# Both halves of x side by side in the array for the q, zp and zn products

## The diff under test

For the q, zp and zn chunks, `xo` now lies in pairs, (row, high or low). A matmul loads 64 prompt rows, high and low beside each other, as 128 columns of the array, and passes w high and then w low: two matmuls per k tile instead of three. The bank then holds 128 rows, two of each prompt row, and the halo row isn't computed. The turn is a matmul with a constant that adds the two rows of a pair. The sample row is multiplied in fp32 by VectorE, one 128x512 multiply-add per k tile into `zs`, ahead of the unit's low split; TensorE sums it over the partitions with a column of ones when the chunk is turned. The other products (u, gn, ga) read `xo` through a view with a stride of two.

```diff
--- before.py
+++ after.py
@@ -59,7 +59,9 @@
 
 
 K_ID, K_QPOS, K_PIDX, K_HALO, K_GRP, K_CEND, K_RCNT = 0, 128, 129, 130, 131, 139, 155
-NCONST = 155 + 4 * OWN
+K_PAIR = 155 + 4 * OWN
+K_ONE = K_PAIR + NR
+NCONST = K_ONE + 1
 
 R, H = 5, 3
 R_LATE = 9
@@ -138,6 +140,7 @@
 
 PARTS = {"q": 4, "gn": 1, "u": 4, "zp": 4, "zn": 4, "ga": 4, "gb": 4, "a": 2, "b": 2, "out": 4}
 CHUNK = 512
+TWIN = {(kind, c) for kind in ("q", "zp", "zn") for c in range(2)}
 
 OUT_PART = [divmod(j, 4) for j in range(12)]
 OUT_PART[3:5] = OUT_PART[4:2:-1]
@@ -147,6 +150,15 @@
 TURN = 2
 TURN_AT = {SLOT[u] + TURN: (m, u) for m, u in enumerate(TURNED)}
 CHUNK_NO = {(u[0], u[1] // PARTS[u[0]]): m for m, u in enumerate(TURNED)}
+
+TWINS = [(u[0], u[1] // PARTS[u[0]]) for u in TURNED if (u[0], u[1] // PARTS[u[0]]) in TWIN]
+TWIN_NO = {c: n for n, c in enumerate(TWINS)}
+
+
+def chunk_of(u):
+
+    return (u[0], u[1] // PARTS.get(u[0], 1))
+
 
 A0 = CHUNK_NO[("a", 0)]
 BANK = [4 + m % 2 if m < A0 else 4 + (m - A0 + A0 % 2) % 4 for m in range(len(TURNED))]
@@ -221,7 +233,7 @@
 
         raw7, = overlay(("raw7", [P, UNIT], F32))
         raw7_r, = overlay(("raw7_r", [P, UNIT], F32R))
-        xo = sb("xo", [P, KD, 2, NX], F32R)
+        xo_pairs = sb("xo_pairs", [P, KD, NX, 2], F32R)
         qT, zp, zn, ga = sb("qT", [P, NH, NR]), sb("zp", [P, 8, NR]), sb("zn", [P, 8, NR]), sb("ga", [P, 16, NR])
         uT, pa, pb_ = sb("uT", [P, 8, NX]), sb("pa", [P, 2, NX]), sb("pb_", [P, 2, NX])
         mp = sb("mp", [P, 8, NR])
@@ -238,11 +250,14 @@
         cmask, cm01 = sb("cmask", [P, PBLK]), sb("cm01", [P, PBLK])
         pcs8, pcg8, mk, sc32 = sb("pcs8", [8, NBLK]), sb("pcg8", [8, NBLK]), sb("mk", [8, NSEL]), sb("sc32", [8, NSEL])
         pcs, pns = sb("pcs", [NBLK, 8]), sb("pns", [1, 16])
-        nat = sb("nat", [NX, 2, CHUNK])
+        nat = sb("nat", [P, 2, CHUNK])
+        xs = sb("xs", [P, KD])
 
         pb = [ctx.enter_context(nc.psum_tensor(f"bank{i}", [P, 512], F32)) for i in range(8)]
         ident = cst[:, K_ID:K_ID + P]
         S8 = S8_all[0:8, :]
+        zs = ga[:, :, :].rearrange("p (b c) r -> p b (c r)", b=2)[:, :, 0:CHUNK]
+        xo = xo_pairs[:, :, :, :].rearrange("p k r s -> p k s r")
         mS = prob[:, :, 0:4 * NR].rearrange("p b (t r) -> p b t r", t=4)
 
         flat_hid = hid[:, :, :, :].rearrange("p h g n -> p (h g n)")
@@ -260,6 +275,7 @@
         hi_done, lo_done, unit_used = sem("hi_done"), sem("lo_done"), sem("unit_used")
         kv_a, kv_b = sem("kv_a"), sem("kv_b")
         nat_done, turned, posted = sem("nat_done"), sem("turned"), sem("posted")
+        z_done = sem("z_done")
 
         const_in, page_in, idx_ready = sem("const_in"), sem("page_in"), sem("idx_ready")
         out_done, u_out = sem("out_done"), sem("u_out")
@@ -504,6 +520,18 @@
                     last = pe.matmul(out, x[:, k, 0, rows], low[:, cs], start=False, stop=(k == kt - 1))
                 last.then_inc(unit_used, 1)
 
+            def twin_product(u, bank):
+
+                high, low = high_of(u), low_of(u)
+                part, kt = u[1] % PARTS[u[0]], 4 * PARTS[u[0]]
+                pe.wait_ge(lo_done, SPLIT_NO[u] + 1)
+                for kk in range(4):
+                    k, cs = part * 4 + kk, slice(kk * CHUNK, (kk + 1) * CHUNK)
+                    rows = xo_pairs[:, k, HALO:HALO + OWN, :].rearrange("p r s -> p (r s)")
+                    pe.matmul(bank[:, :], rows, high[:, cs], start=(k == 0), stop=False)
+                    last = pe.matmul(bank[:, :], rows, low[:, cs], start=False, stop=(k == kt - 1))
+                last.then_inc(unit_used, 1)
+
             def last_product(u):
 
                 tile, k0, n = FIN[u[1]]
@@ -523,6 +551,16 @@
                 pe.wait_ge(nat_done, m + 1)
                 if m == 0:
                     pe.wait_ge(const_in, 96)
+                if chunk_of(u) in TWIN_NO:
+                    c = TWIN_NO[chunk_of(u)]
+                    pe.wait_ge(z_done, c + 1)
+                    for i in range(4):
+                        out = pb[BANK[m]][:, i * NR:(i + 1) * NR]
+                        pe.matmul(out, nat[:, m % 2, i * P:(i + 1) * P], cst[:, K_PAIR:K_PAIR + NR], start=True, stop=False)
+                        last = pe.matmul(out[:, S_COL:NR], zs[:, c % 2, i * P:(i + 1) * P], cst[:, K_ONE:K_ONE + 1],
+                                         start=False, stop=True)
+                    last.then_inc(turned, 1)
+                    return
                 for i in range(tiles):
                     last = pe.transpose(pb[BANK[m]][0:width, i * n:(i + 1) * n], nat[0:n, m % 2, i * width:(i + 1) * width],
                                         ident[0:n, 0:n])
@@ -755,7 +793,10 @@
                         pe.wait_ge(yl_done, 1)
                     if kind == "b" and j == 0:
                         pe.wait_ge(ol_done, 1)
-                    product(u, *rows_of.get(kind, (xo, kept)), pb[BANK[m]])
+                    if chunk_of(u) in TWIN_NO:
+                        twin_product(u, pb[BANK[m]])
+                    else:
+                        product(u, *rows_of.get(kind, (xo, kept)), pb[BANK[m]])
 
 
         @block.scalar
@@ -790,7 +831,7 @@
             def keep_chunk(u):
 
                 m = CHUNK_NO[(u[0], u[1] // PARTS[u[0]])]
-                n, width = (NX if u[0] == "u" else NR), (GATES if u[0] == "gn" else CHUNK)
+                n, width = (NX if u[0] == "u" else P if chunk_of(u) in TWIN_NO else NR), (GATES if u[0] == "gn" else CHUNK)
                 used(act, u)
                 if m >= 2:
                     act.wait_ge(turned, m - 1)
@@ -920,9 +961,31 @@
         def _(dve):
             stt = dve.scalar_tensor_tensor
 
+            def sample_product(u, r):
+
+                part, c = u[1] % PARTS[u[0]], TWIN_NO[chunk_of(u)]
+                z = zs[:, c % 2, :]
+                slot_in(dve, u)
+                if part == 0 and c >= 2:
+                    dve.wait_ge(turned, CHUNK_NO[TWINS[c - 2]] + 1)
+                for kk in range(4):
+                    w, k = r[:, kk * CHUNK:(kk + 1) * CHUNK], 4 * part + kk
+                    if k == 0:
+                        last = dve.tensor_scalar(z, w, xs[:, 0:1], None, ALU.mult)
+                    else:
+                        last = stt(z, w, xs[:, k:k + 1], z, ALU.mult, ALU.add)
+                    if k == 4 * PARTS[u[0]] - 1:
+                        last.then_inc(z_done, 1)
+                    dve.drain()
+
             def split_lo(u):
                 r, h, lo = parts(u)
+                if chunk_of(u) in TWIN_NO:
+                    sample_product(u, r)
                 dve.wait_ge(hi_done, SPLIT_NO[u] + 1)
+                if u[0] == "xo":
+                    dve.tensor_copy(xs[:, :].unsqueeze(2), r[:, :, NX - 1:NX])
+                    dve.drain()
                 dve.tensor_tensor(lo, r, h.bitcast(F32), ALU.subtract).then_inc(lo_done, 1)
 
             def keep_kv(t):
@@ -1306,6 +1369,8 @@
     k[:, K_HALO] = float(c > 0)
     k[0:8, K_GRP:K_GRP + 8] = np.kron(np.eye(NKV), np.ones((G, G)))
     k[:, K_CEND:K_CEND + PBLK] = order[CB - 1::CB]
+    k[:, K_PAIR + 1:K_PAIR + 1 + OWN] = np.repeat(np.eye(OWN), 2, axis=0)
+    k[:, K_ONE] = 1.0
     for g, w in enumerate(POOL_W):
         k[:, K_RCNT + g * OWN:K_RCNT + (g + 1) * OWN] = 1.0 / np.minimum(OWN * c + np.arange(OWN) + 1, w)
     return k
```

## The computation

```
h = x @ w_in + b_in                      # fp32, x (rows, 2048)
u, z_pool, q, kv, g_nsa, z_nsa, g_mrg = split(h)
...
a = (y_pool * silu(z_pool)) @ w_up_pool
b = (o_nsa  * silu(z_nsa )) @ w_up_nsa
x = layer_norm(ALPHA * x + (sigmoid(g_A) * a + sigmoid(g_B) * b) @ w_out)
```

## Baseline

| | |
|---|---|
| median of three timed executions | 556.28 us (555.72 to 560.96) |
| span of the profiled execution, slowest core | 558.5 us (cores: 540.3 to 558.5) |
| TensorE matmul busy | 498.4 us, 89%, 3036 matmuls |
| TensorE weight load busy | 367.0 us, 66% |
| VectorE busy | 333.4 us, 60%, 345 instructions |
| ScalarE busy | 263.8 us, 47% |
| HBM traffic | 249 GB/s over the span |

### Its profile

The page is one execution under the profiler, slowest core; times in us unless marked ns, Lnnn a source line. Parts: engine busy times, 40 slices in busy tenths (PEclk is TensorE's granted clock), DMA queues, the critical chain, the costliest instruction groups (busy, mean ns, idle before and its releaser), DMA issues.

```text
span 558.5 us, 7930 instructions; the slowest of 8 cores (540.3 to 558.5 us)
## 1 busy us (share of the span) xinstructions
PE 498.4 (89%) x3036; PEld 367.0 (66%) x3036; DVE 333.4 (60%) x345; ACT 263.8 (47%) x221; POOL 121.0 (22%) x110
## 2 busy tenths in 40 slices
PE   0899978999399999999999969999999999799970
PEld 0896857887296887978789635664565456465570
DVE  1665525260536464465716767778779567687883
ACT  3546233250425443333433666586367656576621
POOL 2028900037200001010000880006482010000002
PEclk9999997999699999999999989999999999899995
DMA  8999987694858696986855999995799979999901
GB/s 237 311 296 288 286 188 239 193 309 144 229 190 259 208 291 119 237 277 176 279 140 185 277 311 337 339 316 194 231 286 303 348 227 255 341 331 343 342 5 38
DMA packets 22508, 138.27 MB, mean 248 GB/s; under 512 B 3822, under 2 KB 3966, under 8 KB 7394
## 3 DMA queue, kind: packets, MB, share of 16 engines
q1 hardware_dynamic: 17592, 124.09, 70.6%
q0 software_dynamic: 4880, 13.69, 10.0%
HBM read 136.56 MB, written 2.31 MB: 249 GB/s over the span
## 4 chain that ended last, share of the span: by engine, by line
PE 71%; DMA 13%; DVE 4%; another core or an unknown queue 3%; issue 3%; ACT 3%; DVEq 1%; SPq 0%; ACTq 0%
DMA raw<-units 13%; PE bank L502 11%; PE bank L503 11%; PE bank L504 11%; PE bank L487 8%; PE bank L488 8%; PE bank L489 8%; DVE raw_r L926 3%; ACT hi L772 2%; PE bank L542 2%; PE bank L645 1%; PE bank L671 1%; PE bank L706 1%; PE bank L618 1%
## 5 line engine op out<-in xcount | busy, mean ns | idle before, releaser
L926 DVE TENSOR_TENSOR raw_r<-raw,hi 128x2048 fp32r<-128x2048 f32 (+1 forms) x110 | 247.1, 2254 | 118.9 <-ACT hi L772 117.6
L772 ACT ACTIVATE hi<-raw 128x2048 fp32r<-128x2048 f32 (+1 forms) x110 | 206.3, 1884 | 150.5 <-DMA raw<-units 116.8
L487 PE MATMUL bank<-xall,hi 128*128 128x256 f32 (+1 forms) x384 | 110.8, 289 | 19.6 <-DVE raw_r L926 19.6
L502 PE MATMUL bank<-hi,xo 128*66 128x512 f32 (+2 forms) x272 | 106.4, 393 | 8.7 <-DVE raw_r L926 8.7
L489 PE MATMUL bank<-xall,raw_r 128*128 128x256 f32 (+1 forms) x384 | 110.1, 287 | 0.0
L488 PE MATMUL bank<-xall,hi 128*128 128x256 f32 (+1 forms) x384 | 110.0, 287 | 0.0
L504 PE MATMUL bank<-raw_r,xo 128*66 128x512 f32 (+2 forms) x272 | 104.6, 387 | 0.6 <-issue 0.6
L503 PE MATMUL bank<-hi,xo 128*66 128x512 f32 (+2 forms) x272 | 104.9, 387 | 0.0
L487 PEld LDWEIGHTS bank<-xall,hi 128*128 128x128 f32 x384 | 74.6, 194 | 20.4 <-issue 19.8
L488 PEld LDWEIGHTS bank<-xall,hi 128*128 128x128 f32 x384 | 74.8, 195 | 0.3
L489 PEld LDWEIGHTS bank<-xall,raw_r 128*128 128x128 f32 x384 | 74.3, 193 | 0.0
(11 more groups left out here) (254 smaller groups left out, 581.4 us busy)
## 6 DMA issues: line engine op xcount, KB each, us to landing
raw<-units SPq DMA_DIRECT2D x112, 1024.0 KB, 16.9
raw<-x_all SPq DMA_DIRECT2D x4, 1028.0 KB
raw<-units SPq DMA_DIRECT2D x2, 512.0 KB, 14.2
raw<-x_own SPq DMA_DIRECT2D x1, 640.0 KB
gain_b<-ln POOLq DMA_DIRECT2D x1, 528.0 KB, 8.9
shift_b<-ln POOLq DMA_DIRECT2D x1, 528.0 KB, 14.3
xnat<-x_nat POOLq DMA_DIRECT2D x1, 528.0 KB, 20.5
y<-xnat SPq DMA_DIRECT2D x4, 130.0 KB
```

What stands on the lines that cost most here:

```text
L487: pe.matmul(out, wh, xall[:, 0, k, cols], start=(k == 0), stop=False)
L502: pe.matmul(out, x[:, k, 0, rows], high[:, cs], start=(k == 0), stop=False)
L772: act.activation(h, r, ACT.Copy).then_inc(hi_done, 1)
L926: dve.tensor_tensor(lo, r, h.bitcast(F32), ALU.subtract).then_inc(lo_done, 1)
```

## Timing with the edit

The kernel now needs 4.1% more time.

The changed kernel took 580.19 us (median of 5, 577.23 to 591.41) against 555.80 us in the same comparison (555.37 to 560.96). The ratio is 1.0407, 95% interval 1.0354 to 1.0460: about 22.6 us lost (0.0407 x 555.80).

What follows compares the result with a forecast made beforehand. VectorE's serial chain of multiply-adds and low splits was taken to delay the next key block: 2.5 us in each of two zp stretches and about 4 for q, +9 to 10 in all, less perhaps 2, giving 563 us (549 to 574).

Steps and rivals of the forecast that it cites:

- 2.8 us of VectorE a unit: Ahead of each changed unit's low split: four 128x512 multiply-adds with drains add 2.8 us, 67 us in all.
- 12.5 us from 191.24: Four-unit zp stretch: VectorE's remaining multiply-adds and low splits take 12.5 us, so the key block starts at 203.7, not 201.18.
- +2.5 us a stretch of zp, +4 for q, level for three units: Two four-unit zp stretches lose 2.5 us each, the five-unit q stretch about 4; three-unit stretches (q, zn) stay level.
- 2 us handed back by buffers freed earlier: First two units of each stretch: transfers and buffers given back earlier return perhaps 2 us.
- 22 us leave TensorE if nothing else binds: TensorE, 24 changed units: each loses four of twelve matmuls, 0.92 us, so 22 us go if nothing else binds.
- The way to the other side: VectorE's operations hide in its waits, TensorE keeps two thirds of 22 us: 542 us; chance of over 1% faster 0.18.

## Afterwards

### Why the prediction was right in direction and wrong in size

The main cause of the outcome is VectorE's order. The 90 multiply-adds and 6 multiplies of the sample row stand, unit by unit, in front of the low split that releases TensorE. With them left out alone, the loss of 22.6 us is gone (ratio 1.0013, 0.9970 to 1.0056). Put alone into the kernel before, they cost 12.1 us (1.0218, 1.0144 to 1.0292). The prediction named this and forecast a slower kernel, 563 us within 549 to 574; it came to 580.19. It found less than a third of the size (7 us of 22.6), because its sum had VectorE's chain too short and starting too early, and priced neither the new turn nor TensorE's clock. A stretch below is a group of units between two key and value blocks; the prediction's sum took it that VectorE's serial chain, multiply-adds and low splits in turn, sets when the next key block can start. Step by step:

- **Step "2.8 us of VectorE a unit": mis-sized.** Four multiply-adds with their drains took 3.36 us. In a stretch of four, where two such groups stand in the chain, that is 1.1 us more than in the sum. The sum took 0.57 to 0.7 us an operation (a quarter of the 2.29 us of a low split is 0.57, and a reduction over 512 columns took 0.68), but one multiply-add takes 0.75 us, and with the drains their starts follow 0.81 to 0.83 us apart. The Trainium skill (VectorE: DVE Perf Modes, the section on the TRN2 errata) puts an fp32 tensor_tensor of 512 columns at 691 ns; four of that would be 2.8 us, an estimate from its figure. No tensor_tensor of 128x512 ran here; one of 8x512 took 0.67 us, and the multiply-add (a scalar_tensor_tensor) at 0.75 us and its drain lie above that figure.
- **Step "12.5 us from 191.24": its start was missed.** The sum let the chain of a stretch of four zp units start 1.2 us behind the end of the key block, as in the kernel before. The turn, which transposes a finished chunk, was not priced at all. It is eight matmuls in 1.70 us instead of four transposes in about 0.2. VectorE's store waits for it, so that the chain began 2.14 us after the key block's end (192.39 against 190.25). With the old turn put back into the changed kernel, it began 1.10 us after, and the time fell by 9.2 us, some 5 either way (ratio 1.0241, 1.0169 to 1.0313, for 1.0407), near six turns' 1.5 us. How much of it goes through TensorE and how much through VectorE's later start was not separated.
- **Missing step: the clock.** The sum took TensorE at full speed once it was released, 0.23 us a matmul. But after waits of 2.5 and 3.5 us in a row, the fourth unit's eight matmuls came at 0.43 us, 3.4 us in place of 1.85, so that the next key block started 1.3 us after VectorE's chain had ended, and some key blocks took 12.2 to 12.9 us for 11.6. With unused matmuls in these waits the kernel took 570.06 us, ratio 1.0291 (1.0250 to 1.0333) for 1.0407, 6.4 us back, some 4 either way. The Trainium skill (TensorE: Matmul & The Clock Gate, Part 1) says the clock is at half rate by default and activity releases it, with 427 and 216 ns between starts of 512 columns; this case agrees in kind, at 0.43 us where the granted clock was half and 0.23 where it was full.
- **Step "+2.5 us a stretch of zp, +4 for q, level for three units": too small.** Measured, on the cores that the lengths were read from, +4.7 and +5.8 for zp, +6.2 for the five q units with 1.3 back in the next stretch, and +2.5 for zn0 to zn2. For the second zp stretch the terms account for the gap: the sum had it 2.5 us longer; the chain started 0.95 us later than in the sum, took 13.4 us instead of 12.5, and TensorE's half clock added 1.3, together 5.7 of the 5.8 us measured. The order of the sizes was roughly right. The next step, 2 us handed back by buffers freed earlier, does not show: the last key block started 19.6 us later.
- **Step "22 us leave TensorE if nothing else binds": the condition was false.** With no sample work at all and the old turn, the paired matmuls gave 1.7 us (ratio 0.9969, 0.9929 to 1.0008). With no sample work and the new turn, the stretches of zp ran in 9.7 and 10.4 us instead of 11.2 and 11.1. High and low split, fed by transfers and by buffers that TensorE gives back, need about as long as the old products did. TensorE looked like the one limit because it never stood still there; the next limit lay about 1 us a stretch behind it. Whether a lower clock also took part of the gain there (0.97 against 0.99 before) stays open.
- **The way to the other side** had VectorE's operations hide in its waits for ScalarE and the transfers. Such waits are real (VectorE's waits before low splits fell from 118.9 to 67.5 us), and half of the multiply-adds cost only 6.7 us (2.2 by the medians). The whole of them did not fit.

The clock's 6.4, the turn's 9.2 and VectorE's 12.1 us (the multiply-adds put alone into the kernel before) make 27.7, against 22.6 measured. With 4 to 5 us either way on each, the two need not differ; nor must such costs add, for each was measured with the others in place or away, and one wait shortened lets another come to the front.

### What to carry to other kernels

Before moving work from the busiest engine to one with idle time, follow the chain behind it: what counts is not the share of time in which VectorE is free but what it hands out next, and in which order. Look also at how far behind the busiest engine the second limit lies, for that is all that a cut there can bring; here 22 us of matmuls were worth 1.7, and 4 at the most by the interval. And if the change makes TensorE wait, price the half clock after the waits as well as the waits.

### What the runs showed of the hardware

- A scalar_tensor_tensor of 128x512 in fp32, SBUF to SBUF, took 0.75 us (90 of them), a tensor_scalar of the same size 0.48. Four scalar_tensor_tensor with a drain after each took 3.36 us to the next operation.
- After waits of 2.5 and 3.5 us in a row, TensorE's 512-column matmuls started 0.43 us apart instead of 0.23 (granted clock 0.90 over the stretch). After waits of 1.1 and 2.6 us the same place ran at 0.23 us on one core of an execution and at 0.43 on another.
- A matmul against one column of fp32 is not nearly free: four pairs of a 66-column and a one-column fp32 matmul took 1.70 us, and the one-column one started 0.17 us after the other and the next pair 0.19 us later (190.09, 190.26, 190.45).
- Unused work on TensorE can make a kernel faster: 88 extra matmuls of 512 columns, in its waits, brought 6.4 us, some 4 either way.
